# A hybrid decoder layer on eight cores: the sample states' decay, increment and store are moved out of the retention stage

**Profiler page.** The page is one execution under the profiler, slowest core; times in us unless marked ns, Lnnn a source line. Parts: engine busy times, 40 slices in busy tenths (PEclk is TensorE's granted clock), DMA queues, the critical chain, the costliest instruction groups (busy, mean ns, idle before and its releaser), DMA issues.

```text
span 1470.1 us, 25515 instructions; the slowest of 8 cores (1465.2 to 1470.1 us)
## 1 busy us (share of the span) xinstructions
PE 1422.8 (97%) x8940; PEld 765.5 (52%) x8940; DVE 726.8 (49%) x993; ACT 511.5 (35%) x899; POOL 367.8 (25%) x454
## 2 busy tenths in 40 slices
PE   7789999999999999999999999999999999999997
PEld 5445455455455455555454555555544555455543
DVE  3567777768777741111467744563233223322266
ACT  2467555455555541111544311253100111011122
POOL 1346456456556440000233200111000000000012
PEclk9999999999999999999999999999999999999999
DMA  9599799789979956140420533443253033030013
GB/s 201 144 239 218 199 207 241 181 201 241 205 192 223 225 157 96 26 62 1 60 30 1 96 56 52 101 130 58 36 80 46 12 58 46 13 58 1 1 74 158
DMA packets 132414, 162.59 MB, mean 111 GB/s; under 512 B 39169, under 2 KB 90625, under 8 KB 132290
## 3 DMA queue, kind: packets, MB, share of 16 engines
q1 hardware_dynamic: 84962, 114.30, 27.6%
q0 software_dynamic: 47328, 46.66, 22.7%
HBM read 155.05 MB, written 44.17 MB: 136 GB/s over the span
## 4 chain that ended last, share of the span: by engine, by line
PE 86%; DVE 7%; issue 2%; DMA 2%; ACT 1%; POOL 1%; DVEq 0%; SPq 0%; POOLq 0%; ACTq 0%
PE PS L747 10%; PE PS L771 10%; PE PS L751 10%; PE PS L319 10%; PE PS L396 8%; PE PS L312 7%; PE PS L384 4%; PE PS L655 4%; PE PS L646 4%; PE PS L598 3%; PE PS L703 3%; PE PS L612 3%; PE PS L505 2%; PE PS L495 1%; DVE MT L1091 1%
## 5 line engine op out<-in xcount | busy, mean ns | idle before, releaser
L319 PE MATMUL PS<-W,XT 128*128 128x512 bf16 x1024 | 244.3, 382 | 0.0
L1393 DVE TENSOR_TENSOR MT<-PS,TM 128x384 bf16<-128x384 f32 (+2 forms) x110 | 64.7, 588 | 238.6 <-PE PS L751 235.1
L1031 ACT ACTIVATE TM<-PS 128x384 f32<-128x384 f32 (+2 forms) x110 | 56.7, 515 | 341.6 <-PE PS L747 282.8
L747 PE MATMUL PS<-XT,W 128*128 128x384 bf16 (+2 forms) x880 | 171.5, 338 | 0.3 <-ACT XT L1019 0.3
L751 PE MATMUL PS<-XT,W 128*128 128x384 bf16 (+2 forms) x880 | 171.5, 338 | 0.0
L771 PE MATMUL PS<-W,MT 128*128 128x512 bf16 x704 | 152.5, 379 | 0.0
L319 PEld LDWEIGHTS PS<-W,XT 128*128 128x128 bf16 x1024 | 96.7, 98 | 99.4 <-issue 2.4
L1478 POOL TENSOR_TENSOR stat<-stat,cstt 128x1 f32<-128x1 f32 (+1 forms) x115 | 24.2, 210 | 435.4 <-ACT TM L881 178.6
L751 PEld LDWEIGHTS PS<-XT,W 128*128 128x128 bf16 x880 | 86.1, 98 | 67.4
L747 PEld LDWEIGHTS PS<-XT,W 128*128 128x128 bf16 x880 | 85.9, 98 | 67.5 <-issue 0.7
L312 PE MATMUL PS<-XT,W 128*128 128x384 bf16 (+2 forms) x640 | 118.6, 339 | 0.7 <-ACT XT L796 0.4
(11 more groups left out here) (141 smaller groups left out, 2084.4 us busy)
## 6 DMA issues: line engine op xcount, KB each, us to landing
MT<-st_in SPq DMA_DIRECT2D x39, 512.0 KB, 5.9
rss<-MT SPq DMA_DIRECT2D x39, 512.0 KB, 4.2
W<-w_in POOLq DMA_DIRECT2D x16, 1024.0 KB, 15.3
TM<-st_in SPq DMA_DIRECT2D x25, 512.0 KB, 5.5
rss<-TM SPq DMA_DIRECT2D x25, 512.0 KB, 4.4
W<-w_ffn_in POOLq DMA_DIRECT2D x10, 1024.0 KB, 13.3
GT<-xp SPq DMA_DIRECT2D x16, 512.0 KB, 10.6
TM<-xp SPq DMA_DIRECT2D x16, 512.0 KB, 3.6
```

The costliest lines, as they stand in the source:

```text
L319: ins = eng.matmul(PS[0:e - a, bank, :], XT[:, kc, a:e], w[:, kc, :], start=(kc == 0), stop=(kc == 7))
L747: ins = eng.matmul(PS[:, pr[0], 0:e - a], w[:, kc, (fl % 4) * 128:(fl % 4 + 1) * 128], XT[:, kc, a:e], start=(kc == 0), stop=(kc == 7))
L1393: TT(out=MT[:, un[2], a:e], in0=PS[:, pr[1], 0:e - a], in1=SL[gi % 3][:, 0:e - a], op=ALU.mult).then_inc(f_done, 1)
```

**Starting point.**

| | before |
|---|---|
| median of 3 runs | 1471.55 us (1471.52 to 1473.04) |
| the profiled execution | 1471.68 us |
| span of its slowest core in the profile | 1470.1 us |
| TensorE busy | 1422.8 us, 97% |
| VectorE busy | 726.8 us, 49% |
| ScalarE busy | 511.5 us, 35% |
| GpSimd busy | 367.8 us, 25% |
| read from and written to device memory | 155.05 MB, 44.17 MB |
| DMA engines busy in the stretch 200 to 340 us | 0.91 |
| DMA engines busy in the stretch 1080 to 1200 us | 0.36 |

**Reference program.**

```python
def retention(q, k, v, state0):
    """... identical to S_t = g S_{t-1} + k_t v_t^T, o_t = q_t S_t."""
...
    q = rotary(q.reshape(B, T, RET_HEADS, RET_DK), pos)
    k = rotary(k.reshape(B, T, RET_HEADS, RET_DK), pos) * (RET_DK ** -0.5)
    o, new_state = retention(q, k, v, ret_state0.astype(jnp.float32))
    o = head_rms(o).reshape(B, T, RET_V)
    branch_ret = (jax.nn.silu(g.astype(jnp.float32)) * o).astype(x.dtype) @ w_ret_o
    gu = jax.nn.gelu(gu)
    gv = layer_norm(jax.nn.gelu(gv), gm_ln_g, gm_ln_b)
    branch_gm = chunk_gmlp(gu, gv, gm_ws, gm_bs) @ w_gm_o
    m = jax.nn.sigmoid(a_ret) * branch_ret + jax.nn.sigmoid(a_gm) * branch_gm
    h = x + (m @ w_o).astype(x.dtype)
    hn = rms_norm(h, norm_ffn_g)
    f_gate, f_up = jnp.split(hn @ w_ffn_in, 2, axis=-1)
    h = h + ((jax.nn.silu(f_gate) * f_up) @ w_ffn_down).astype(x.dtype)
```

**Change tried.** The retention stage reads each state only to compute the output. Decay and increment of a state are done by VectorE in `state_update`, 13 of them between the units of branch A, 6 in the merge and 45 in the feed-forward stage; the state is read a second time for it, and the value row comes to all partitions by a DMA from a row in device memory (`vrow`), written once per head. The output is put together from the decay times (query times old state) plus (query . key) times value. The key transposes go to PSUM bank 4. All weights lie packed in device memory in the order in which a tile takes them, and a state's two halves lie side by side.

```diff
-NSD = 5
+NSD = 4
+NLB = 3
+A_UPD = {3 + 2 * i: i for i in range(13)}
+B_UPD = {6 + 4 * i: 13 + i for i in range(6)}
+F_UPD = {4 + 3 * i: 19 + i for i in range(45)}
...
# TensorE
+        def sample_vt(h):
+            if due(vs_ev, h + 1):
+                eng.wait_ge(vs_ev, h + 1)
+            for f in range(4):
+                ins = eng.matmul(PS[0:NS, 0, f * 128:(f + 1) * 128], vbs[h % 2][:, f, :], ident[:], start=True, stop=True)
+            ins.then_inc(vt_full, 1)
...
@@ sample_o
+            if b == NS - 1:
+                for hf in range(2):
+                    ins = eng.matmul(PS[:, 7, 280:280 + NS], ones16, qkp[h % 2][:, hf, :], start=(hf == 0), stop=(hf == 1))
...
-            kt = bfbank(6)[:, 0:256].rearrange("p (a b) -> p a b", b=128)
+            kt = bfbank(4)[:, 0:256].rearrange("p (a b) -> p a b", b=128)
...
-            if due(go_ok, n):
-                eng.wait_ge(go_ok, n)
+            if due(s_up, n):
+                eng.wait_ge(s_up, n)
             for hf in range(2):
                 ins = eng.transpose(kt[:, hf, :], qk[:, 2 + hf, o0:o0 + 128], ident[:])
             ins.then_inc(kt_full, 1)
...
+            if due(go_ok, n):
+                eng.wait_ge(go_ok, n)
             ins = eng.matmul(PS[:, 6, :], scm[n % 2], vb[n % 3], start=True, stop=(c == 0))
...
-            for hf in (1, 0):
-                if hf == 0:
-                    if due(sst, n):
-                        eng.wait_ge(sst, n)
-                else:
-                    if due(s_up, n):
-                        eng.wait_ge(s_up, n)
+            for hf in range(2):
                 ins = eng.matmul(PS[:, 4 + hf, :], kdt[n % 2][:, hf * 128:(hf + 1) * 128], vb[n % 3], start=True, stop=True)
...
-            if due(s_up, n + 1):
-                eng.wait_ge(s_up, n + 1)
-            for j in range(4):
-                ins = eng.matmul(PS[:, 4, j * 128:(j + 1) * 128], vbs[:, j, c:c + 1].to_broadcast([128, 128]), ident[:], start=True, stop=True)
-            ins.then_inc(svb_full, 1)
...
# VectorE
-        def sample_state(n):
-            h, b = divmod(n, NCH)
+        def state_update(u):
+            h, b = divmod(u, NCH)
+            if due(d_li[u % NLB], 16 * (u // NLB + 1)):
+                eng.wait_ge(d_li[u % NLB], 16 * (u // NLB + 1))
+            eng.tensor_scalar(out=LB[u % NLB], in0=LB[u % NLB], scalar1=GAM[h], scalar2=None, op0=ALU.mult).then_inc(l_dk, 1)
...
+            if due(d_lv[u % 2], 16 * (u // 2 + 1)):
+                eng.wait_ge(d_lv[u % 2], 16 * (u // 2 + 1))
...
             for hf in range(2):
-                ins = STT(out=SD[n % NSD][:, hf, :], in0=PS[:, 4, :], scalar=ksc[h % 2][:, hf, b:b + 1], in1=SD[n % NSD][:, hf, :],
+                ins = STT(out=LB[u % NLB][:, hf, :], in0=lvb[u % 2], scalar=ksc[h][:, hf, b:b + 1], in1=LB[u % NLB][:, hf, :],
                           op0=ALU.mult, op1=ALU.add)
-            ins.then_inc(sst, 1)
+            ins.then_inc(l_st, 1)
...
-            eng.tensor_copy(out=sos[h % 2][:, :, b], in_=PS[:, 7, 256:260]).then_inc(so_ev, 1)
+            if b == NS - 1:
+                TT(out=sot, in0=vbs[h % 2], in1=PS[:, 7, 280:280 + NS].unsqueeze(1).to_broadcast([128, 4, NS]), op=ALU.mult).then_inc(so_qk, 1)
+            eng.tensor_scalar(out=sos[h % 2][:, :, b], in0=PS[:, 7, 256:260], scalar1=GAM[h], scalar2=None, op0=ALU.mult).then_inc(so_ev, 1)
+            if b == NS - 1:
+                TT(out=sos[h % 2], in0=sos[h % 2], in1=sot, op=ALU.add).then_inc(so_cb, 1)
...
         for n in range(N):
...
-            if n > 0:
-                sample_state(n - 1)
...
         for k in range(2, 40):
             a_mul(k)
+            if k in A_UPD:
+                state_update(A_UPD[k])
...
             b_mul_add(k)
+            if k in B_UPD:
+                state_update(B_UPD[k])
...
         for u in range(len(FUNITS)):
...
+            if u in F_UPD:
+                state_update(F_UPD[u])
...
# ScalarE
         def sd_cast(n):
-            if due(sst, n + 1):
-                eng.wait_ge(sst, n + 1)
+            if due(d_si[n % NSD], 16 * (n // NSD + 1)):
+                eng.wait_ge(d_si[n % NSD], 16 * (n // NSD + 1))
...
# GpSimd
-        def decay(n):
-            if due(d_si[n % NSD], 16 * (n // NSD + 1)):
-                eng.wait_ge(d_si[n % NSD], 16 * (n // NSD + 1))
-            eng.tensor_scalar(out=SD[n % NSD], in0=SD[n % NSD], scalar1=GAM[n // NCH], scalar2=None, op0=ALU.mult).then_inc(sdk, 1)
...
+            off, nkc, ncol = TILES[name]
+            src = w_all[off:off + 128 * nkc * ncol].rearrange("(p x) -> p x", p=128)
+            if ncol == 512:
+                eng.dma_start(out=W[i][:, 0:nkc, :].rearrange("p a b -> p (a b)"), in_=src).then_inc(d_w[i], 16)
...
# SyncE
+        def row_load(u):
...
+            if due(l_st, u - 1):
+                eng.wait_ge(l_st, u - 1)
+            eng.dma_start(out=lvb[u % 2], in_=vrow[h:h + 1, DV * b:DV * (b + 1)].partition_broadcast(128)).then_inc(d_lv[u % 2], 16)
+
+        def old_load(u):
+            h, b = divmod(u, NCH)
+            if due(d_lo[u % NLB], 16 * (u // NLB)):
+                eng.wait_ge(d_lo[u % NLB], 16 * (u // NLB))
+            eng.dma_start(out=LB[u % NLB].rearrange("p a b -> p (a b)"), in_=st_in[b, h]).then_inc(d_li[u % NLB], 16)
+
+        def new_store(u):
+            h, b = divmod(u, NCH)
+            if due(l_st, u + 1):
+                eng.wait_ge(l_st, u + 1)
+            eng.dma_start(out=rss[b, h], in_=LB[u % NLB].rearrange("p a b -> p (a b)")).then_inc(d_lo[u % NLB], 16)
+
+        def update_states(us):
+            u0, u1 = us[0], us[-1] + 1
+            row_load(u0)
+            for u in range(u0, u0 + NLB):
+                old_load(u)
+            row_load(u0 + 1)
+            for u in range(u0, u1):
+                new_store(u)
+                if u + 2 < u1:
+                    row_load(u + 2)
+                if u + NLB < u1:
+                    old_load(u + NLB)
```

More of the change, by code:

```diff
@@ L66, in _host_consts @@
     cst[:, 142] = 1.0
+    cst[:, 143] = 1.0 / 16
     c["cst"] = cst.astype(np.float32)
@@ L73, in _host_consts, with _slices, _tiles @@
     return c
+def _slices(name):
+    kind = name[0]
+    if kind == "qk":
+        return [("w_in", 0, 1024, C_Q + name[1] * DK, DK), ("w_in", 0, 1024, C_K + name[1] * DK, DK)]
+    if kind in ("v", "g"):
+        return [("w_in", 0, 1024, (C_V if kind == "v" else C_G) + name[1] * DV, DV)]
+    if kind == "wro":
+        return [("w_ret_o", name[2] * 1024, 1024, name[1] * 512, 512)]
+    if kind in ("ar", "gv", "gu", "agm"):
+        return [("w_in", 0, 1024, {"ar": C_AR, "gv": C_GV, "gu": C_GU, "agm": C_AG}[kind] + name[1] * 512, 512)]
+    if kind == "wgm":
+        return [("w_gm_o", 0, 1024, name[1] * 512, 512)]
+    if kind == "wo":
+        return [("w_o", 0, 1024, name[1] * 512, 512)]
+    f0, nf = PARTS[name[1]]
+    if kind in ("fg", "fu"):
+        return [("w_ffn_in", 0, 1024, (0 if kind == "fg" else DFF) + f0 + name[2] * 512, min(512, nf - name[2] * 512))]
+    return [("w_ffn_down", f0, nf, name[2] * 512, 512)]
+def _tiles():
+    off, tiles = 0, {}
+    for name in _tables()[0]:
+        sl = _slices(name)
+        nkc, ncol = sl[0][2] // 128, sum(q[4] for q in sl)
+        tiles[name] = (off, nkc, ncol)
+        off += 128 * nkc * ncol
+    return tiles, off
 def _tables():
@@ L114, in dout @@
         return nc.dram_tensor(name, list(shape), dt, kind="ExternalOutput").ap()
[L116 to L119, removed]
+    xp = din("xp", [SEQ, D]); xs = din("xs", [NS, D]); st_in = din("st_in", [NS, H, 128, 2 * DV])
+    TILES, W_LEN = _tiles()
+    w_all = din("w_all", [W_LEN])
     g_mix = din("g_mix", [1, D]); g_ffn = din("g_ffn", [1, D]); g_fin = din("g_fin", [1, D])
@@ L176, in build_program @@
     rc = view(MTf, 8192, [2, 512], F32); rs = view(MTf, 12288, [2, 512], F32)
-    SD = [view(MTf, 16384 + 4096 * i, [2, DV], F32) for i in range(3)] + [view(TMf, 20992 + 4096 * i, [2, DV], F32) for i in range(2)]
+    SD = [view(MTf, 16384 + 4096 * i, [2, DV], F32) for i in range(3)] + [view(TMf, 20992, [2, DV], F32)]
     SDb = [view(MTf, 28672 + 2048 * i, [2, DV], BF16) for i in range(2)]
@@ L185, in build_program @@
     sq = view(TMf, 19968, [DV], BF16)
-    vbs = view(TMf, 29184, [4, NS], BF16)
+    vst = view(TMf, 25088, [DV], BF16)
+    vbs = [view(TMf, 26112 + 128 * i, [4, NS], BF16) for i in range(2)]
+    ksc = [view(TMf, 28672 + 128 * i, [2, NS], F32) for i in range(H)]
+    qsc = [view(TMf, 29184 + 64 * i, [2, NS], BF16) for i in range(2)]
     sgs = [view(TMf, 29312 + 128 * i, [4, NS], BF16) for i in range(2)]
-    qsc = [view(TMf, 29568 + 64 * i, [2, NS], BF16) for i in range(2)]
-    ksc = [view(TMf, 29696 + 128 * i, [2, NS], F32) for i in range(2)]
-    sos = [view(TMf, 29952 + 256 * i, [4, NS], F32) for i in range(2)]
+    sos = [view(TMf, 29568 + 256 * i, [4, NS], F32) for i in range(2)]
+    qkp = [view(TMf, 30080 + 128 * i, [2, NS], F32) for i in range(2)]
```

(110 more changed lines are left out.)

83 lines of the change are left out of this document (37 added, 46 removed).

**After the run.** New time over old: 1.0043, so close to no change.

| | before | changed |
|---|---|---|
| median | 1472.75 us | 1480.95 us |
| fastest run | 1471.26 us | 1471.36 us |
| ratio to before | 1 | 1.0043, 95% interval 1.0025 to 1.0061 |
| the profiled execution | 1471.68 us | 1480.73 us |
| span of its slowest core | 1470.1 us | 1479.2 us |

A forecast was written before the change was run, and what follows sets the result against it. TensorE was taken to bound the kernel; 28 us of gains, less 3 us added on TensorE, less 3 us of transfer waits, plus 1 us from the queues, gave 23 us net: 1449 us, range 1434 to 1464.

The forecast's parts named there:

- 25 us gained in retention: Retention: gains of 28 us, less 3 us added on TensorE by value transposes and q.k sums.
- TensorE bounds the kernel, and each state's four matmuls that spread the value row are worth 0.22 us, 14 us in all: Retention: removing four matmuls from TensorE's list for each of 64 sample states gains 0.22 us each, 14 us.
- 14 us more of TensorE's waits in retention go: Retention: transposes' waits for VectorE's gated output shrink 9 us, score-mask waits 3, value-row bank and state product 2.
- An update costs VectorE about 2.7 us, most of it hidden: Later stages: 45 updates add 121 us to VectorE in feed-forward, mostly hidden by TensorE working over 8 us ahead.
- The first updates of three stages may wait for transfers, 3 us in all: Later stages: the first updates of each of three stages may wait for transfers, costing 3 us in all.
- Packed weights relieve the queues, worth perhaps 1 us: Transfer queues: packed weights and halved stores relieve them early, gaining perhaps 1 us.
- The strongest way to slower: Updates: VectorE waits for state or row, PSUM results behind; 0.7 us idle for each of 64, 1492 us; slower 0.08.

**Why the prediction was wrong.**

It said 1449 us (1434 to 1464), from 25 us gained in retention, 3 us lost to late transfers and 1 us gained by packing. The kernel came out 6.3 us slower (ratio 1.0043, 1.0025 to 1.0061).

**The main cause is the transfers of the late updates, which land too late beside the packed weight loads.** VectorE works in order and stands waiting for a state or a value row, 109.4 us in 31 waits on the slowest core; behind it wait results of TensorE in PSUM, and TensorE runs out of banks. With the transfers of the updates left out and all their arithmetic kept, the kernel took 1453.1 us; with the transfers kept and the arithmetic cut to 4 of 512 elements, 1481.3 us, the changed kernel's time. With the packing of the weights alone undone it took 1458.8 us, 20.5 us less than the changed kernel (by the ratios, as all differences here). Without late transfers the change would thus have come out inside the predicted range, but from a smaller gain in retention than was summed up for it.

Point by point:

- *TensorE bounds the kernel, and each state's four matmuls that spread the value row are worth 0.22 us, 14 us in all.* Right. Retention ends 16.4 to 19.4 us earlier on the eight cores (16.4 on core 5, from 527.3 to 510.9 us), where 25 was summed up; by that price the matmuls are most of it, though no run took them away alone.
- *14 us more of TensorE's waits in retention go.* Mis-sized. The waits before the key transposes did go, but TensorE now waits elsewhere: the output matmul alone waits 13.8 us (8.4 for the score mask, 4.7 for nothing that the profile shows, 0.7 for ScalarE). The waits meant here, before the transposes, for the mask, on the value-row bank and on the state product, were 20.2 us on core 2, whose trace was read, and 17.2 us on core 5 (8.3 before the transposes, 5.9 for the mask, 3.0 others). So 6.4 us came of it on core 2 and 3.4 us on core 5, not 14.
- *An update costs VectorE about 2.7 us, most of it hidden.* Over-sized, and rightly called hidden: the row of the decay shows 0.69 us, not 1.2, and that of the increment 1.42 us for its two halves, 2.1 us together, and the kernel with the arithmetic alone shows no wait of TensorE over 0.6 us after branch A.
- *The first updates of three stages may wait for transfers, 3 us in all.* This is the step that failed. The kernel without the late transfers against the changed one: (1.0043 - 0.9851) x 1472.8 = 28 us. The estimate set TensorE's slack of over 8 us against VectorE's 2.7 us of work, and took no account of how long a state takes to land when weights are in flight. In the merge the first one held VectorE until 24 us after its issue, behind 4 MB of weights; moving the merge's updates six units later, with the loads issued at the same time, gave 10.6 us back. The merge's stall was 7.5 to 8.2 us of idle TensorE on all eight cores. In the feed-forward stage, where VectorE meets 45 updates, one stall was 11.7 us long; it ended at 1099.4 us, 110 us into the stage and so not at its first updates, and came behind two weight loads issued at 1072 and 1073 us.
- *Packed weights relieve the queues, worth perhaps 1 us.* Wrong in sign. Packing cuts the weights' packets from 47,328 to 8,416 and their share of the DMA engines from 22.7% to 20.0%, but each piece then takes 0.80 us instead of 0.12 us, by the packet records of one core. A state or a row, 128 pieces whatever its size, can then stand behind long weight pieces. The Trainium skill, "DMA: Bandwidth & Descriptors", section "Queues, rings and completion order", states that each DMA engine goes round the queues that have work and drains a whole packet from one, typically 9 to 17 descriptors, before it goes on. The runs agree in what follows from taking turns: with small weight pieces the merge's states land in 9.7 us instead of 15.1, and weights for the output projection in 34.5 us, where the packed weights issued in that stretch took 16.3 in the median. The turns themselves are not seen in a trace, nor how many of the pieces recorded there make one turn; and packing changes the weights' order in memory together with their piece size. So that the packing costs 20.5 us here is shown, and that it does so by the length of its pieces is argued.
- *The strongest way to slower, VectorE standing at a late transfer, at 0.7 us of idle TensorE for each update, 0.08 for slower.* It was this, at about 28 / 64 = 0.4 us for each, gathered in a few stalls of 3 to 12 us, and its chance was too low for the same reason as the 3 us were: a transfer beside the weights had no time to land priced in.

The rows matter beyond their 128 KB. With the broadcasts left out the kernel took 1452.6 us; with rows of the same size read from 128 different addresses, 1465.3 us. So 13.8 of the 28.6 us that they cost come from reading one address range 128 times. The other half stays with rows from different addresses; no run took it apart, and that they are further transfers in the queue is what is left to explain it. These parts overlap with that of the packing and don't add up: with the rows taken away, or the packing undone, the kernel comes within 6 us of the one without any late transfers.

What stays open: why the feed-forward stage's stalls are worse on one die (medians of 1464.9 and 1476.5 us by die in the changed kernel's profile, and the other way round with the merge's updates moved; the merge's stall was the same on both), and how the packing alone, in the kernel before, would do.

**What to carry to other kernels.**

Work moved off the bounding stage brings its transfers along, and they must be priced where they land: from issue to landing beside the other transfers in flight there, against the slack of the engine that waits in order, not by their mean or by the arithmetic. A load that is not urgent and goes in large pieces may hold up an urgent one in small pieces; try it in small pieces (20.5 us here), or let the urgent one have longer before it is needed (10.6 us here). A median over the run hides this: it moved by 0.3 us at most when the packing was undone, and the few late ones had made the stalls. A wait read on one core belongs to that core: compare the same core, and ask which instruction will wait next for the same engine.

**What the runs showed of the hardware.**

- 46.66 MB of weights took 20.0% of the DMA engines' time in 8 KB packets and 23.2% in 1 KB packets; the kernel with the small ones was 20.5 us faster.
- 1 KB packets that all read the same 1 KB took 103 ns in the mean on core 7, those that read different rows 52 ns, with the same median of 46 ns: the difference lies in a few slow ones.
- An 8.2 us wait of TensorE cost 10.7 us: the granted clock fell to 0.50, the 1.2 GHz level, and the next 16 matmuls took 2.5 us more.
- VectorE's multiply-add of 128x512 took 749 ns from SBUF with a bf16 operand, about as long as the one from PSUM before (741 ns); the multiply by a constant of 128x1024 f32 in SBUF took 688 ns.
